# A dense pass over the second expert table for two of nine token tiles

### Which function is being tuned?

```python
def peer_chunk(xc, w_query, sub_keys, peer_u, peer_v):
    ...
    idx = jnp.take_along_axis(cand_i, top_pos, axis=-1)      # 8 heads x 16 per token
    g = jax.nn.softmax(top_s, axis=-1)
    u = peer_u[idx]
    a = jax.nn.gelu(jnp.einsum('cd,chkd->chk', xc, u).astype(jnp.float32), approximate=False)
    v = peer_v[idx]
    return jnp.einsum('chk,chkd->cd', (g * a).astype(v.dtype), v).astype(xc.dtype)
```

### Which lines change?

Tiles 2 and 3 keep their gathers from the first table, and lose those from the second. Their weights are kept (in `gw`), and while tiles 5 to 8 are picked, a dense pass makes up for them: the expert numbers are split into a high and a low half (`d_ab`), transposed with the weights (`d_T`, `d_cp`), and for each token two one-hot matrices are compared on DVE (`oh`) and multiplied on PE (`wm`), which gives the token's weights over all 128x64 experts of one half of the table; ACT copies them to SBUF (`we`). Then the table is read once, in 128 blocks of 128 rows (`vl`), and each block is multiplied with the two tiles' weights into four PSUM banks (`dm`). At the end the residual is added and the rows are stored (`hl`, `dy`, `ys`). The steps of the pass are spread over the last group's picks, from 25 picks after their begin. The rule of `ON_DVE` counts the new steps. Some semaphores are merged, the index buffers become 4 instead of 3, and the working regions become one tensor that the pass uses once the layers are done.

```diff
+    PASSES = [(2, 3)]
+    DENSE = [t for pair in PASSES for t in pair]
+    GATHERED = [t for t in range(NT + 1) if t not in DENSE]
+    AO = {t: k for k, t in enumerate(GATHERED)}
...
+    NB = NK // 2
+    NTOK = 4
+    NPIECE = 2 * P // NTOK
+    NEV = NPIECE // 2
+    OHR, VRR = 3, 3
...
+    def dense(ps):
...
+        for j in range(2):
+            put(j, "d_ab", ps, j)
+            put(j + 1, "d_T", ps, j)
+            put(j + 2, "d_cp", ps, j)
+        at = 3
+        for half in range(2):
+            for p in range(NPIECE):
+                put(at + p, "oh", ps, half, p)
+                put(at + p + 1, "wm", ps, half, p)
+                if p % 2:
+                    put(at + p + 1, "we", ps, half, p // 2)
+            at += NPIECE + 2
+            for b in range(NB):
+                put(at + b - 2, "vl", ps, NB * half + b)
+                put(at + b, "dm", ps, NB * half + b)
+            at += NB
+        for j in range(2):
+            put(at - 2 + j, "hl", ps, j)
+            put(at + 1 + j, "dy", ps, j)
+            put(at + 2 + j, "ys", ps, j)
...
     def cost(stage, args):
 
+        if stage in ("dm", "wm", "d_T"):
+            return {"dm": 4.2, "wm": 0.9, "d_T": 0.7}[stage], 0
+        if stage in ("oh", "dy", "d_ab"):
+            return 0, {"oh": 1.3, "dy": 1.3, "d_ab": 0.9}[stage]
...
+        passed = list(itertools.accumulate([0.0] + [2.6 if tile_of(n) in AO else 1.5 for n in range(n0, n1)]))
+        n = 0
         for slot, wt in zip(slots, weights):
-            DUE.setdefault(n0 + int((n1 - n0) * run / total), []).append(slot)
+            while passed[n + 1] <= passed[-1] * run / total:
+                n += 1
+            DUE.setdefault(n0 + n, []).append(slot)
...
+    for ps, pair in enumerate(PASSES):
+        spread(dense(ps), max(ENDS[pair[1]] + 4, START[FIRST[LASTG]] + 25), NPK - 6 if ps + 1 == len(PASSES) else ENDS[PASSES[ps + 1][1]] + 4)
...
     for m in range(NPK):
+        if tile_of(m) not in AO:
+            ON_DVE.append(False)
+            ON_PE.append(False)
+            continue
...
-                    if m >= 0:
-                        t = tile_of(m)
-                        if m >= RING:
+                    if m >= 0 and tile_of(m) in AO:
+                        t, v = tile_of(m), CV[m]
+                        if v >= RING:
...
+                def vl(ps, b):
...
+                    if b >= 3:
+                        sp.wait_ge(dm_d, NK * ps + b - 2)
+                    sp.dma_start(vr[u % VRR], vtab[:, b, :]).then_inc(wu_in[u % VRR], 16)
...
+                def wm(ps, half, p):
...
+                    for a in range(NTOK):
+                        c = (p % 2 * NTOK + a) * NB
+                        ins = pe.matmul(pb[:, 4, c:c + NB], oh_a[o % OHR][:, a, :], oh_b[o % OHR][:, a, :],
+                                        start=True, stop=True)
+                    ins.then_inc(wm_d, 1)
...
+                def dm(ps, b):
...
+                    pe.wait_ge(wu_in[u % VRR], vr_in(u))
+                    for j in range(2):
+                        for half in range(2):
+                            ins = pe.matmul(pb[:, 2 * j + half, :], dw[j][:, b % NB, :],
+                                            vr[u % VRR][:, half * 512:(half + 1) * 512], start=(b == 0), stop=(b == NK - 1))
+                    ins.then_inc(dm_d, 1)
...
+                def we(ps, half, e):
...
+                    if e == 0 and o:
+                        act.wait_ge(dm_d, NB * (2 * ps + half))
+                    j, t0 = e // (NEV // 2), e % (NEV // 2) * 2 * NTOK
+                    act.activation(dw[j][:, :, t0:t0 + 2 * NTOK], pb[:, 4, :].rearrange("p (t b) -> p b t", b=NB),
+                                   ACT.Copy).then_inc(we_d, 1)
...
-                    dve.tensor_tensor(wgt[:, q % 4, :], gel[:, q % 2, :], gw[:, t % NI, k:k + GRP], ALU.mult
-                                      ).then_inc(w_d, 1)
+                    w = gw[:, t % NI, k:k + GRP]
+                    dve.tensor_tensor(wgt[:, q % 4, :] if t in AO else w, gel[:, q % 2, :], w, ALU.mult).then_inc(w_d, 1)
...
+                def oh(ps, half, p):
...
+                    dve.tensor_tensor(oh_a[o % OHR], iota[:].unsqueeze(1).to_broadcast(shape),
+                                      dT[:, j, 0, t0:t0 + NTOK].unsqueeze(2).to_broadcast(shape), ALU.is_equal)
+                    for a in range(NTOK):
+                        t = t0 + a
+                        ins = dve.tensor_scalar(oh_b[o % OHR][:, a, :], iota[:, half * NB:(half + 1) * NB],
+                                                dT[:, j, 1, t:t + 1], dT[:, j, 2, t:t + 1], ALU.is_equal, ALU.mult)
+                    ins.then_inc(oh_d, 1)
```

More of the change, by code:

```diff
@@ L157, in tile_of, with y_upto @@
         return [t for t in range(NT + 1) if START[t] <= n < ENDS[t]][0]
+    PASSES = [(2, 3)]
+    DENSE = [t for pair in PASSES for t in pair]
+    assert S not in DENSE and NPICK == P and D == 1024
+    GATHERED = [t for t in range(NT + 1) if t not in DENSE]
+    AO = {t: k for k, t in enumerate(GATHERED)}
+    def y_upto(par):
+        return len([t for t in GATHERED if AO[t] % 2 == par])
+    CV = [0]
+    for n in range(NPK):
+        CV.append(CV[-1] + (tile_of(n) in AO))
+    VPICK = [n for n in range(NPK) if tile_of(n) in AO]
+    NB = NK // 2
[3 more added lines that the diff above has]
+    OHR, VRR = 3, 3
+    NT_D = 2 * len(PASSES)
     RINGW, NWO = 4, 4
@@ L406, in choose, with put @@
         return slots
+    def dense(ps):
+        slots = {}
+        def put(s, stage, *args):
+            slots.setdefault(s, []).append((stage, args))
+        for j in range(2):
[18 more added lines that the diff above has]
+            put(at + 2 + j, "ys", ps, j)
+        return [slots.get(s, []) for s in range(max(slots) + 1)]
     def cost(stage, args):
+        if stage in ("dm", "wm", "d_T"):
+            return {"dm": 4.2, "wm": 0.9, "d_T": 0.7}[stage], 0
+        if stage in ("oh", "dy", "d_ab"):
+            return 0, {"oh": 1.3, "dy": 1.3, "d_ab": 0.9}[stage]
         g = args[0] if args else LASTG
@@ L506, in build @@
         ON_DVE.append(pick)
+        ON_PE.append(not pick)
     CPE, CDV = [0], [0]
     for n in range(NPK):
-        CPE.append(CPE[-1] + (not ON_DVE[n]))
+        CPE.append(CPE[-1] + ON_PE[n])
         CDV.append(CDV[-1] + ON_DVE[n])
@@ L683, in build @@
         sk = R1[:, 0:NPC * P].rearrange("n (a k) -> n a k", k=P)
+        dw = [R[:, j * NB * P:(j + 1) * NB * P].rearrange("p (b t) -> p b t", t=P) for j in range(2)]
+        DV0 = 2 * NB * P
+        assert len(PASSES) == 1 and VRR <= RINGW
+        vr = [R[:, DV0 + k * D:DV0 + (k + 1) * D] for k in range(VRR)]
+        DO0 = DV0 + VRR * D
+        OHN = NTOK * (NK + NB)
+        oh_a = [R[:, DO0 + k * OHN:DO0 + k * OHN + NTOK * NK].rearrange("p (t a) -> p t a", t=NTOK) for k in range(OHR)]
+        oh_b = [R[:, DO0 + k * OHN + NTOK * NK:DO0 + (k + 1) * OHN].rearrange("p (t b) -> p t b", t=NTOK)
+                for k in range(OHR)]
+        DT0 = DO0 + OHR * OHN
+        dT = R[:, DT0:DT0 + 6 * P].rearrange("p (j x t) -> p j x t", j=2, x=3)
+        assert DT0 + 6 * P <= 22624
+        ab_f = [R[:, DO0 + j * OHN:DO0 + j * OHN + 2 * P].rearrange("p (x k) -> p x k", x=2) for j in range(2)]
+        ab_i = [R[:, DO0 + j * OHN + 2 * P:DO0 + j * OHN + 4 * P].bitcast(U32).rearrange("p (x k) -> p x k", x=2)
+                for j in range(2)]
+        vtab = peer_v[0].rearrange("(a b) d -> a b d", b=NK)
         pb = top.enter_context(nc.psum_tensor("pb", [P, 6, 512], F32))
         pY = top.enter_context(nc.psum_tensor("pY", [P, 2, 512], F32))
-        c_sel, c_rcnt, c_i2, c_hr, c_mem, c_one, gain_in, ones_out, sk_in, skT_d, skT_c = (
-            sem(x) for x in ("c_sel", "c_rcnt", "c_i2", "c_hr", "c_mem", "c_one", "gain_in", "ones_out", "sk_in", "skT_d", "skT_c"))
+        c_sel, c_hr, c_one, gain_in, ones_out, sk_in, skT_d, skT_c = (
+            sem(x) for x in ("c_sel", "c_hr", "c_one", "gain_in", "ones_out", "sk_in", "skT_d", "skT_c"))
         dve_s, act_s = sem("dve_s"), sem("act_s")
@@ L735, in build @@
         y_out = [sem("y_out0"), sem("y_out1")]
+        oh_d, wm_d, we_d, dm_d, dy_d = (sem(x) for x in ("oh_d", "wm_d", "we_d", "dm_d", "dy_d"))
         def run_slot(stages, slot):
@@ L1408, in picks @@
                         fold()
-                    if not 0 <= m < NPK or ON_DVE[m]:
+                    if not 0 <= m < NPK or not ON_PE[m]:
                         return
@@ L1426, in _ @@
                          "s_pT": s_turn, "s_o": s_outputs, "gb": gates, "h_mm": h_mm, "hn_T": hn_turn, "q_mm": q_mm,
-                         "s_mm": s_mm}, picks)
+                         "s_mm": s_mm, "d_T": d_turn, "wm": wm, "dm": dm}, picks)
             @block.scalar
@@ L1632, in gexp, with d_cp @@
                     act.activation(dif[0:rows], dif[0:rows], ACT.Exp, accum_out=gsum[0:rows]).then_inc(ge_d, 1)
+                def d_cp(ps, j):
+                    k = 2 * ps + j
```

(46 more changed lines are left out.)

172 lines of the change are left out of this document (105 added, 67 removed).

### What does the profiler show before the change?

How to read it: one execution, slowest core, us unless ns; L and a number is a source line. 1 busy time by engine, 2 the same in 40 slices (tenths; PEclk the granted TensorE clock), 3 DMA queues, 4 the chain that set the end, 5 groups by cost and what they waited for, 6 DMA issues and landing times. The chain is left out here.

```text
span 3792.6 us, 30932 instructions
## 1 busy us (share of the span) xinstructions
PE 2994.4 (79%) x7908; PEld 1408.7 (37%) x7908; DVE 2687.4 (71%) x6159; ACT 889.0 (23%) x1921; POOL 2504.3 (66%) x2196
## 2 busy tenths in 40 slices
PE   6797898679796879887889789876667767766767
PEld 3565344345562534333334333322222222222222
DVE  1217788776778878788989788887567756765555
ACT  2102333312121234213423122222112212221111
POOL 0005754656786555568888776677777777777776
PEclk9798999877798989998989999999999989998888
DMA  5239998898899999999999999999999999999999
GB/s 143 88 129 351 379 363 299 304 321 326 328 404 404 372 340 339 327 326 360 343 366 382 401 408 402 388 376 365 397 402 362 374 388 401 375 361 406 409 409 374
DMA packets 444148, 1326.53 MB, mean 350 GB/s; under 512 B 63047, under 2 KB 108775, under 8 KB 443962
## 3 DMA queue, kind: packets, MB, share of 16 engines
q0 software_dynamic: 313344, 1140.99, 78.7%
q1 hardware_dynamic: 122693, 177.79, 13.9%
q10 hardware_dynamic: 7936, 5.77, 0.5%
HBM read 1296.15 MB, written 28.25 MB: 349 GB/s over the span
## 5 line engine op out<-in xcount | busy, mean ns | idle before, releaser
L1418 PE MATMUL pY<-vbuf,dg 128*128 128x512 f32 (+1 forms) x2936 | 1526.3, 653 | 515.9 <-DMA vbuf<-in_peer_v_dram,idx 416.8
L788 POOL DMA_INDIRECT ubuf<-in_peer_u_dram,idx x1088 | 1245.4, 1145 | 781.5 <-DVE idx L2024 324.3
L2034 DVE CUSTOM_DVE_ANT_0 ubuf<-ubuf,hnf 128x1024 f32<-128x1024 f32 x1088 | 1323.9, 1222 | 519.0 <-DMA ubuf<-in_peer_u_dram,idx 507.2
L801 POOL DMA_INDIRECT vbuf<-in_peer_v_dram,idx x1088 | 1256.0, 1154 | 492.3 <-issue 289.0
L1418 PEld LDWEIGHTS pY<-vbuf,dg 128*128 128x128 f32 (+1 forms) x2936 | 546.5, 201 | 1378.1 <-DMA vbuf<-in_peer_v_dram,idx 737.4
L2056 DVE SCALAR_TENSOR_TENSOR acc<-vbuf,wgt,acc 128x1024 f32<-128x1024 f32 x354 | 454.0, 1282 | 58.3 <-DMA vbuf<-in_peer_v_dram,idx 51.7
L1648 ACT ACTIVATE dg<-ident,wgt 128x128 f32<-128x128 f32 (+1 forms) x734 | 264.7, 389 | 899.2 <-DVE wgt L2042 895.7
L1332 PE MATMUL pb<-R,RW 128*128 128x256 f32 (+2 forms) x1152 | 367.0, 478 | 20.7 <-DMA RW<-in_w_in_dram 18.3
L1332 PEld LDWEIGHTS pb<-R,RW 128*128 128x128 f32 x1152 | 223.0, 194 | 162.0 <-issue 107.3
L1640 ACT ACTIVATE gel<-dots 128x4 f32<-128x4 f32 x272 | 55.8, 205 | 943.8 <-DVE dots L2034 943.2
L1376 PE MATMUL pb<-R,RW 128*128 128x256 f32 (+2 forms) x768 | 253.8, 485 | 13.2 <-DMA RW<-in_w_query_dram 12.4
(11 more groups left out here) (224 smaller groups left out, 2259.2 us busy)
## 6 DMA issues: line engine op xcount, KB each, us to landing
RW<-in_w_in_dram SPq DMA_DIRECT2D x12, 2048.0 KB, 18.3
RW<-in_w_in_dram SPq DMA_DIRECT2D x24, 1024.0 KB, 12.0
RW<-in_w_query_dram SPq DMA_DIRECT2D x24, 1024.0 KB, 22.9
ubuf<-in_peer_u_dram,idx POOLq DMA_INDIRECT x1088, 7.7
vbuf<-in_peer_v_dram,idx POOLq DMA_INDIRECT x1088, 7.7
RW<-in_w_out_dram SPq DMA_DIRECT2D x12, 1024.0 KB, 9.2
R<-in_x_prompt_dram SPq DMA_DIRECT2D x16, 512.0 KB, 10.9
RW<-in_cache_k_dram SPq DMA_DIRECT2D x32, 256.0 KB, 7.0
```

What stands on the lines that cost most here:

```text
L788: pool.indirect_dma_start(out=ubuf[:, n % RING, :], out_offset=None, in_=peer_u[0], in_offset=bass.IndirectOffsetOnAxis(ap=idx[:, t % NI, ...
L801: pool.indirect_dma_start(out=vbuf[:, m % RING, :], out_offset=None, in_=peer_v[0], in_offset=bass.IndirectOffsetOnAxis(ap=idx[:, t % NI, ...
L1418: ins = pe.matmul(pY[0:rows, half, :], dg[:, CPE[m] % RDG, 0:rows], vbuf[:, m % RING, half * 512:(half + 1) * 512], start=first, stop=(t ! ...
L2034: dve.tensor_tensor_reduce(ubuf[:, n % RING, :], ubuf[:, n % RING, :], hnf[:, par, :], 1.0, 0.0, ALU.mult, ALU.add, dots[:, q % 2, n % GRP ...
```

### What were the times without the change?

| | |
|---|---|
| median of 3 runs | 3792.2 us (3788.77 to 3796.41) |
| profiled execution: time, span | 3794.54 us, 3792.6 us |
| busy: PE, DVE, POOL, ACT | 79%, 71%, 66%, 23% |
| moved | 1326.53 MB, mean 350 GB/s |
| queue of POOL's gathers | 1140.99 MB, 78.7% of 16 engines' span |
| mean granted TensorE clock | 0.914 of full speed |

### What did the forecast say?

The prediction took nothing as free in the first stretch, DVE as its limit after the change, and DMA as pacing the last: 3792 - 205 + 190 = 3777 us, predicted as 3775 us, range 3695 to 3860.

### What happened to the run time?

Run time went up by 1.4%.

The changed kernel took 3845.2 us (median of 6 runs, 3834.4 to 3846.8) against 3790.5 us before (6 runs): a ratio of 1.0141, 95% interval 1.0122 to 1.0159, slower by about 54 us. Its profiled execution spans 3832.0 us, 39 us more than the profile of before; it is the shortest execution of the changed kernel, and that of before is one of the longer ones, so the difference between the two traces comes out some 15 us smaller than that between the medians (39 us against 54).

The account below looks back on a forecast made before the run.

Parts of the forecast that it names:

- a small gain: Whole kernel: 3775 us predicted, from 3792 us before the change; faster was given 0.50.
- The first stretch saves 205 us, with DVE 88% busy: Picks of tiles 2 and 3 with last group's layers, 1260 to 2140 us: DVE limits, 880 us become about 675.
- The last stretch costs 190 us: Last group's picks, 2350 to 3780 us: reading the whole table once plus friction adds 190 us in all.
- 173 us for the stream: Last group's picks: 67 MB of table added, 622 MB at 388 GB/s takes 1603 us, 173 more.
- 17 us of friction: Where weights are built while a tile is chosen: DVE and PE need about 3 us a pick against 2.8.
- Traffic paces the last picks, and PE's 650 us fit under it: Last group's picks: DMA sets the pace; PE's blocks, about 535 us, and weight building, some 115 us, fit under it.
- the side that had been called the less likely: Whole kernel slower than before: chance 0.40, against 0.50 for faster; strongest way there 3859 us.

### Why the forecast of a small gain was wrong

**The main cause of the measured outcome.** The change moved bytes out of a stretch that could not turn all of them into time, and put half of them, with 215 us of DVE comparisons, into one where nothing was free. The last 487 picks became 196 us longer: 118 us where the table is streamed (DMA share 1.02 at 406 GB/s) and 79 us where the weights are built (DVE busy 98%). With the stream left out the kernel took 3705.7 us in place of 3845.2, and the stretches of the blocks ran at the pace of before the change, though every block matmul was still done; with the comparisons left out it took 3783.1 us, and the stretches of the weights ran nearly at the pace of before (224 and 165 us against 218 and 163). Against these 196 us, the last group's layers became only 166 us shorter.

**"The first stretch saves 205 us, with DVE 88% busy"** is the step that failed. It took the picks of tiles 2 and 3 as one stretch in which DVE sets the pace throughout, with the layer work in them unchanged. Against 205 us, the last group's layers saved 166. Two things make up the 39 us.

First, the share of 88% was too high, which accounts for about 30 us. With the layer steps spread over the picks as before the change, picks 280 to 512 had 515.5 us of DVE work left, from 668.0; at 88% that would be 586 us, 205 less than the 790.6 us before, just as forecast. They took 615 us, with DVE 84% busy, 175 us less. DVE was not the limit in every part of the layers. In the changed kernel, PE was busy all the time in picks 480 to 528, and halving the dot products gained nothing there; in picks 352 to 416 DVE was busy 133 of 169 us while TensorE ran at a granted clock of 0.58. How the 30 us divide among such places is not shown.

Second, the layer work did not stay where it was, which accounts for the other 9 us. The diff gave a pick without a second gather the weight 1.5 against 2.6 when it spread the layer steps, so steps moved from these picks to those of tile 4, which have both gathers: picks 280 to 512 fell to 575.4 us, with DVE at 88%, and picks 512 to 600 took 342 us instead of 293, PE busy 92%. This could be read from the diff, and it was passed over. The same weights cost 8 us more in the second group's layers. Undone alone, the new spread gave a kernel of 3818.6 us, still slower than before by 0.68% (0.44 to 0.91), so it explains part of the loss and not all of it.

**"The last stretch costs 190 us"** was right in sum (196 from pick 600 on) by luck, since two errors of about 60 us cancelled: 173 us for the stream and 17 us of friction stood against 118 and 79 measured. The stream was put at 173 us, by 622 MB at 388 GB/s; the block stretches became 118 us longer, because with the stream in them DMA ran at 406 to 410 GB/s, where the old kernel had moved 384 and 397 GB/s in the same picks. Leaving the stream out gave back 140 us by the medians and 120 us by the traces. The friction was put at 17 us and the building of the weights cost 79: the comparisons took 215 us of DVE, not 155, since four short ones of 128x64 take 1.0 us together (127.5 us for 512) beside 0.68 us for the long one, and they fall into two stretches beside the choices of the next tiles. In the first of these DVE had been busy 165 of 218 us, which leaves 53 us for half of the 215. The Trainium skill says in "VectorE: DVE Perf Modes", section "The TRN2 errata — SBUF-src ops pay a fixed extra latency per instruction", that VectorE operations reading from SBUF pay an extra latency that is fixed for each instruction, so that many small operands pay it many times; the trace agrees, with 292 ns for a comparison of 8 columns and 323 ns for one of 64.

**"Traffic paces the last picks, and PE's 650 us fit under it"** held where the blocks run: with three of four block matmuls left out, the time was 3843.4 us, the same. It did not hold where the weights are built: DVE paced those picks, and the DMA share fell to 0.91 and 0.93.

**The clock** was not in the forecast. In picks 280 to 512 the granted clock fell from 0.92 to 0.77 once the pick matmuls had gone, so TensorE spent more of the time at 1.2 GHz, the lower of its two levels. "TensorE: Matmul & The Clock Gate" of the Trainium skill, Part 1, ties the level to how busy the engine has been of late, and the trace agrees: with matmuls that nobody reads put into these picks the clock came back to 0.90. These picks then took 583 us in place of 576, with gains and losses inside: picks 352 to 416, at a clock of 0.85 in place of 0.58, took 157 us in place of 169, and the added matmuls cost more than that elsewhere. So the lower clock cost some 6 to 13 us that the forecast left out (the lower figure counts 7 us lost in the 32 picks before against the gain), and is part of why the layers saved less.

**The sum.** Of the 70 us between forecast and median, 39 are the saving that was overrated (205 against 166), 6 the last part, 8 the time up to pick 280, most of it a start that varies by as much between kernels that do the same there; the rest, some 17 us, is mostly the 11 us between the profiled execution of the changed kernel and its median, and can't be placed. The time fell inside the range given, on the side that had been called the less likely.

**What stays open.** What else, beside the clock and the picks where PE is full, kept DVE at 84% in the layers is not shown. How much of the 140 us of the stream would be hidden if it ran under tiles 2 and 3 of another group, where DMA has a share of 0.80, was not tried; nor was spreading the comparisons over the stretches of the blocks, where DVE has a fifth of its time free.

### What carries over to other kernels?

Before moving traffic, price it at the place where it lands: half of the bytes, added where DMA is full, can cost more than all of them save where several engines share the limit, since there the next engine stops the gain early. A busy share taken for a whole stretch hides that its parts have different limits: read it piece by piece before taking one engine's share as the new pace. When a change also alters how other work is spread, sum over everything that shares that spread, not over the stretch that gets lighter. Work that is to hide under DMA has to be spread as thinly as DMA's slack: 215 us of comparisons bunched into two stretches made DVE the limit there, while it had a fifth of its time free in the stretches beside them.

### What did the runs show of the hardware?

- The table's rows, 128 of 4 KB each at a distance of 512 KB, streamed from SyncE's queue beside two gathers a pick from POOL's queue, ran with them at 406 to 407 GB/s and a DMA share of 1.02. Before the change, the gathers with little else beside them had reached 409 to 410 GB/s at a share of 1.03 (2700 to 2800 and 3500 to 3700 us), so the mix of queues brought nothing. "DMA: Bandwidth & Descriptors" of the Trainium skill, section "Issuing engines are not separate DMA queues", says that DMAs of all issuing engines end on the same 16 engines and interleave; the trace agrees.
- A comparison of 128x8 with two scalars per partition takes 292 ns, one of 128x64 323 ns, by their records; issued one behind the other they overlap, and 512 of the latter keep DVE busy for 127.5 us, 0.25 us each. A dot product of 512 columns 688 ns, one of 1024 1.22 us.
- Where DMA set the pace, TensorE's granted clock fell from 0.90 to 0.74 with no change of time (512 us for the same 166 picks, with a quarter of the block matmuls and with all of them). Among the layer steps of picks 352 to 416 it did cost time: at 0.58 one group of matmuls took 929 ns each and the picks 169 us, at 0.85 the same matmuls took 571 ns and the picks 157 us.
